# Attention in an encoder layer: the outputs of a row are turned and kept in the next row

### What is the reference?

```python
s = jnp.einsum('brqhd,brikhd->bhrqik', grid(q).astype(f32), k_rows.astype(f32)) * (Dh ** -0.5)
p = jax.nn.softmax(s + bias[None], axis=(-2, -1))
o = jnp.einsum('bhrqik,brikhd->brqhd', p, v_rows.astype(f32))
```

```python
y = jnp.fft.irfft(jnp.fft.rfft(z, n=2 * L, axis=1) * jnp.fft.rfft(k2, axis=0)[None], n=2 * L, axis=1)[:, :L]
```

### Which lines change?

The transposes of row r's outputs move behind the turning of row r + 1's probabilities, and VectorE's copies of them behind the reciprocals of row r + 1, ahead of the bias. Since the turned probabilities overwrite the bank of the outputs, TensorE now waits for the scaled outputs of the row before there. The last row's outputs are turned and kept after the loops. In TensorE's and VectorE's programs:

```diff
+                def turn_outputs(r):
+                    for p in range(NPAIR):
+                        e.wait_ge(o_kept[p], r + 1)
+                        e.transpose(f_ps[p], od[p][:, :], S.ident[:, :]).then_inc(f_full[p], 1)
+
                 for r in range(ROWS):
                     for p in range(NPAIR):
                         e.wait_ge(exps[p], r + 1)
+                        if r:
+                            e.wait_ge(o_kept[p], r)
                         for c in range(4):
                             m = e.transpose(t_ps[p][:, c, :], sc[p][:, c * P:(c + 1) * P], S.ident[:, :])
                         m.then_inc(p_turned[p], 1)
+                    if r:
+                        turn_outputs(r - 1)
                     piece(done)
...
                         m.then_inc(o_full[p], 1)
-                    piece(done + 1)
-                    for p in range(NPAIR):
-                        e.wait_ge(o_kept[p], r + 1)
-                        e.transpose(f_ps[p], od[p][:, :], S.ident[:, :]).then_inc(f_full[p], 1)
-                    for n in range(done + 2, done_by(r)):
+                    for n in range(done + 1, done_by(r)):
                         piece(n)
                     done = done_by(r)
+                turn_outputs(ROWS - 1)
...
                 for r in range(ROWS):
                     totals(r)
+                    if r:
+                        keep_outputs(r - 1)
                     if r + 1 < ROWS:
                         biased(r + 1)
                     outputs(r)
-                    keep_outputs(r)
                     transform(done_by(r - 1), done_by(r - 2))
+                keep_outputs(ROWS - 1)
                 transform(done_by(ROWS - 1), done_by(ROWS - 2))
```

### What does the profiler show before the change?

The page is one execution under the profiler, slowest core; times in us unless marked ns, Lnnn a source line. Parts: engine busy times, 40 slices in busy tenths (PEclk is TensorE's granted clock), DMA queues, the critical chain, the costliest instruction groups (busy, mean ns, idle before and its releaser), DMA issues. The chain is left out here.

```text
span 1770.2 us, 43986 instructions
## 1 busy us (share of the span) xinstructions
PE 1633.3 (92%) x18642; PEld 1254.8 (71%) x18642; DVE 1144.0 (65%) x1987; ACT 805.2 (45%) x1267; POOL 282.6 (16%) x353
## 2 busy tenths in 40 slices
PE   5999999998999679999977995999999999999995
PEld 4677777786775569999976885776776676677662
DVE  5558888855677446676656675666666566666755
ACT  5337666531322234554543212655555565455543
POOL 0020000002111234554530000100010010010003
PEclk8999999998999899999998996999999999999997
DMA  5214545424215235555553247699999999999927
GB/s 175 84 73 118 147 115 156 119 96 190 71 64 225 79 110 183 173 188 183 169 173 117 72 155 284 270 388 389 369 388 388 370 383 386 383 380 388 383 83 296
DMA packets 159445, 387.95 MB, mean 219 GB/s; under 512 B 67720, under 2 KB 115208, under 8 KB 144873
## 3 DMA queue, kind: packets, MB, share of 16 engines
q1 hardware_dynamic: 146664, 340.39, 52.8%
q0 software_dynamic: 8064, 29.36, 4.2%
q10 hardware_dynamic: 4608, 16.78, 2.3%
HBM read 294.75 MB, written 56.10 MB: 198 GB/s over the span
## 5 line engine op out<-in xcount | busy, mean ns | idle before, releaser
L2483 DVE TENSOR_TENSOR e_rl<-proj,e_rh 128x1024 fp32r<-128x1024 f32 x256 | 307.0, 1223 | 114.8 <-ACT e_rh L2420 114.1
L2420 ACT ACTIVATE e_rh<-proj 128x1024 fp32r<-128x1024 f32 x256 | 263.7, 1057 | 69.3 <-PE e_ph L52 52.3
L2401 PE MATMUL e_py<-mix,proj 128*128 128x512 f32 x512 | 225.0, 592 | 0.7 <-issue 0.7
L52 PE MATMUL e_ph<-e_rh,e_xh 128*128 128x512 f32 x512 | 219.0, 428 | 2.8 <-DVE e_xl L2490 2.6
L52 PE MATMUL e_ph<-e_rh,e_xl 128*128 128x512 f32 x512 | 201.3, 393 | 0.0
L52 PE MATMUL e_ph<-e_rl,e_xh 128*128 128x512 f32 x512 | 200.1, 391 | 0.0
L52 PE MATMUL a_b<-a_xh,a_wh 128*128 128x512 f32 x432 | 177.8, 412 | 5.9 <-DVE a_wl L592 3.4
L2401 PEld LDWEIGHTS e_py<-mix,proj 128*128 128x128 f32 x512 | 97.0, 190 | 110.7 <-issue 108.1
L52 PE MATMUL a_b<-a_xh,a_wl 128*128 128x512 f32 x432 | 170.0, 393 | 0.0
L52 PE MATMUL a_b<-a_xl,a_wh 128*128 128x512 f32 x432 | 169.7, 393 | 0.0
L52 PEld LDWEIGHTS e_ph<-e_rh,e_xh 128*128 128x128 f32 x512 | 97.1, 190 | 28.3 <-issue 8.4
(11 more groups left out here) (399 smaller groups left out, 3363.5 us busy)
## 6 DMA issues: line engine op xcount, KB each, us to landing
proj<-in_moe_w SPq DMA_DIRECT2D x64, 2048.0 KB, 15.3
mix<-in_moe_w SPq DMA_DIRECT2D x32, 2048.0 KB, 8.9
proj<-scan_operands SPq DMA_DIRECT2D x64, 320.0 KB, 3.9
expert_rows<-e_yo ACTq DMA_DIRECT2D x32, 512.0 KB, 11.2
proj<-in_w_in SPq DMA_DIRECT2D x27, 512.0 KB, 4.1
proj<-proj SPq DMA_DIRECT2D x16, 768.0 KB, 4.0
s_rec<-proj SPq DMA_DIRECT2D x16, 768.0 KB, 5.5
scan_operands<-late SPq DMA_DIRECT2D x40, 256.0 KB, 2.6
```

Source lines behind the costliest of these rows:

```text
L52: m = e.matmul(out, lhs[a], rhs[b], start=first and n == 0, stop=last and n == 2)
L2401: m = e.matmul(py[h][:, :], at[:, k, :], w2[j][:, k, h * HALF:(h + 1) * HALF], start=(k == 0), stop=(k == KF - 1))
L2420: e.activation(rh[s % RING][:, :], piece(j, s), ACT.Copy).then_inc(high, 1)
L2483: e.tensor_tensor(rl[s % RING][:, :], piece(j, s), rh[s % RING][:, :].bitcast(F32), ALU.subtract).then_inc(low, 1)
```

### How long did it take before?

| What | us |
|---|---|
| Median of 3 runs (1772.07 to 1773.11) | 1772.72 |
| Profiled execution, its own time | 1772.5 |
| Span of the profile | 1770.2 |
| PE busy in the span | 1633.3 (92%) |
| DVE busy in the span | 1144.0 (65%) |
| PE busy from 425 to 595 us | 153.81 of 170.00 |
| DVE busy from 425 to 595 us | 117.28 of 170.00 |

### Faster or slower?

New time over old: 1.0028, so close to no change.

The changed kernel takes 1778.32 us (median of 8 runs, 1775.39 to 1779.94) against 1772.97 us for the kernel before (8 runs, 1771.58 to 1779.15). The ratio is 1.0028 with a 95% interval of 1.0016 to 1.0039: slower by 0.28%, about 5 us. The span of the profiled execution grew from 1770.2 to 1775.5 us. The last VectorE instruction of the stage, the product into `mix`, started at 590.53 us before and starts at 594.81 us now, so 4.28 of the 5.3 us are there when the stage ends.

The account below looks back on a forecast made before the run. The prediction took TensorE to bound the stage from 425 to 590 us. Its terms summed as 1772.7 - 3.5 - 0.7 + 2.1 = 1770.6 us; it predicted 1770.5 us, range 1766.5 to 1774.5 us.

Parts of the forecast that it names:

- the charge for the clock: Three rows where VectorE combines spectra: later scores and a clock fallen after over 4 us idle, 0.7 us each, 2.1 in all.
- The stronger alternative: Three rows lose 1.2 us (late scores) plus 1.5 us (clock) each, 2 us gained elsewhere: 1778.8 us; slower by over 0.2%: 0.15.
- The lateness: Combining rows: second pair's scores start near 518.7, not 517.50 us, 1.2 us later, some recovered as TensorE's 522.5 wait goes.
- The gain in ordinary rows: TensorE's waits for VectorE's scaled outputs, 7.5 us at weight loads and 2.3 us at matmuls: 3.5 us counted as gained.
- The gain at the end: End of the stage: one 0.7 us output pass runs before the last copies while VectorE would have waited, 0.7 us gained.

### Why was the prediction wrong?

The forecast was 1770.5 us, a small gain; the kernel came out 0.28% slower, at 1778.32 against 1772.97 us.

**Main cause.** In three of the 16 rows (4, 8 and 11) VectorE's copies of the turned outputs now stand behind about 7 us of spectral work. The next scores write to the bank from which these copies read, so TensorE idles 4.94, 4.56 and 3.25 us before them, and each time the granted clock then falls to 0.50. These rows grew by 1.91, 2.92 and 3.25 us, 8.08 us in all. With only the copies moved ahead of the bulk of that work the changed kernel took 1765.99 us; the old kernel, with nothing but the copies put behind that work in the three rows, took 1780.19 us.

**The step that failed: the charge for the clock.** The prediction named the wait, its three rows, and the fallen clock, and charged 0.7 us a row for all of it, 2.1 us. Measured are 8.08 us, 2.7 us a row. With the idle time filled by useless matmuls, so that the wait stayed as long as it was and only the clock was held at 1.00, the changed kernel took 1767.62 us and its three rows 41.42 us; without the filling they take 48.18 us, and they took 40.10 us before the change. Lateness at the full clock, less what the new order gained in these rows, was thus worth 1.32 us over the kernel before, 0.44 us a row, inside the charge. The other 6.76 us, 2.25 us a row, came with the granted clock of 0.50 alone. I had treated the clock as a chance, although the old trace had a 2.81 us idle stretch with the clock at 0.50 behind it, and the new stretch was forecast at over 4 us. The stronger alternative, 1.2 us for the later scores and 1.5 us for the clock in each row, with 2 us gained elsewhere, gave 1778.8 us. It came out near the measured time partly by luck, since its two terms were off in opposite directions.

**Why the old trace's own fallen clock looked cheap.** In the kernel before, row 4 ran its scores at 0.50 and row 8 at 1.00, and yet the rows are equally long, 14.54 and 14.52 us. In both, VectorE came to the bias only when its combination was over, 8.5 us behind the row's start, without waiting for the scores (L991 is the scores, L1082 the bias; first two lines row 4, third line row 8):

```profile
475.67 3.52 PE L991 MATMUL n_s<-proj,n_qd 128*128 128x512 f32 x4 [2.81 <-POOL n_qd L922]
...
478.58 0.67 DVE L1082 SCALAR_TENSOR_TENSOR n_sc<-n_s,n_bias 128x512 f32<-128x512 f32 x1
...
519.01 0.67 DVE L1082 SCALAR_TENSOR_TENSOR n_sc<-n_s,n_bias 128x512 f32<-128x512 f32 x1
```

The slow scores hid behind VectorE's work. In the changed kernel they start only when that work and the first copies are done, so VectorE waits for them: 1.74 us in each of the three rows at the low clock, 0.79 us with the clock held.

**How the clock costs 6.76 us.** Behind the wait the scores took 3.46 to 3.75 us in place of 1.9, the matmuls by the values up to 2.97 in place of 1.95, and in the second of the rows VectorE's bias of the second pair, on which the next row's probabilities hang, started 11.71 us behind the row's start in place of 10.43 us. The Trainium skill, "TensorE: Matmul & The Clock Gate", "HAM oscillation — how this bites in real kernels", tells of waits between short bursts of matmuls that make each burst start at the low clock; this trace agrees, with 0.50 behind all three waits.

**What the wait itself costs.** With the copies made right behind the first two sums of the combination, the three rows took 34.93 us, but row 12 grew by 1.78 us, which makes 36.71 us without the wait for the copies. Against that figure the wait at the full clock costs 4.71 us, and the new order without the wait is worth 3.39 us: 6.76 + 4.71 - 3.39 = 8.08 us. The clock that falls behind the wait costs more than the wait.

**The lateness, and what was won back.** The prediction let only the second pair's scores start 1.2 us late, and expected part of that back because TensorE then no longer waits for the scaled outputs. But the copies of both pairs had moved. With the clock held, in the second of the rows, the first pair's scores started 7.92 us behind the row's start in place of 5.58 us, the second pair's 8.85 in place of 6.98 us: 2.34 and 1.87 us late. Most of it was won back, though mainly elsewhere: before the change VectorE, busy with its combination and then with the first pair, came to the second pair's bias only at 9.84 us, so that at 10.43 us this bias was just 0.59 us late. The wait for the scaled outputs that went away was 0.67 us in the old kernel's row (0.39 and 0.28 us).

**The gain in ordinary rows was no gain.** I counted 3.5 us for waits of TensorE on the scaled outputs, out of 7.5 us at weight loads and 2.3 us at matmuls. Ten ordinary rows have the same length in both traces within 0.02 us, some 8.05 or 9.77 us. The 2.3 us at matmuls were six waits, and none lay in an ordinary row: 0.71 and 0.28 us in row 0, 0.39 and 0.28 in row 8, 0.36 and 0.28 in row 11. Only row 0, where no copies are due yet, shows a gain: 1.90 us, and 1.8 to 1.9 us in the three other kernels with the new order of TensorE. Its two waits are 1.00 us of that; the rest was not followed up, nor were the 0.49 us by which row 14 grew. The waits of the weight loads cost no row anything that shows; that they hid behind matmuls still running is what the equal lengths suggest, it was not tested.

**The gain at the end** was forecast at 0.7 us. One output pass did move ahead of the last copies, and the last row up to the stage's final product became 0.44 us shorter.

### What carries over to other kernels?

When work is deferred on an in-order engine, look at what the deferred item will now stand behind, and who waits for it: a copy of 0.94 us became the last thing before TensorE's next matmuls in three rows of sixteen and decided the result. If TensorE's idle stretch grows beyond one that already shows a fallen clock, charge the slower matmuls behind it in full as soon as another engine waits for them; here they cost 6.76 us where the wait cost 4.71 us, while the same low clock cost nothing in the old row in which VectorE was still busy. And take a gain from waits at matmuls, row by row, not from a stage's sum of waits at weight loads.

### What did the runs show of the hardware that was not expected?

- Matmuls that do nothing useful, put where TensorE waits, shortened three rows by 6.76 us in all, because the granted clock stayed at 1.00 in place of 0.50.
- A float32 matmul over 384 columns shows as two entries in the trace and took 0.645 us at the full clock, nearly twice what I had taken from the lengths in the trace.
- A filling that overran the wait by about 2.5 us gave three rows as long as those with the fallen clock (48.60 against 48.18 us); one that ended before the wait did took 6.76 us off them.
- In the kernel before, a row whose scores ran at a granted clock of 0.50 was as long as its twin at 1.00 (14.54 and 14.52 us).
